# Gate logits in two row groups, and the gate's sums as two rounded products, one chunk later

**Profile.** How to read it: one execution, slowest core, us unless ns; L and a number is a source line. 1 busy time by engine, 2 the same in 40 slices (tenths; PEclk the granted TensorE clock), 3 DMA queues, 4 the chain that set the end, 5 groups by cost and what they waited for, 6 DMA issues and landing times.

```text
span 2152.3 us, 26694 instructions
## 1 busy us (share of the span) xinstructions
PE 2135.8 (99%) x11132; PEld 1816.0 (84%) x11132; DVE 1511.3 (70%) x1804; ACT 1008.6 (47%) x1151; POOL 15.9 (1%) x18
## 2 busy tenths in 40 slices
PE   7999999999999999999999999999999999999999
PEld 6888888888888888888887887888888888888887
DVE  4665566877777777777756656668777777777776
ACT  5765545443444344444456655454444443444342
POOL 0010000000000000000000000000000000000000
PEclk9999999999999999999999999999999999999999
DMA  6655455555555555555554544555555555565554
GB/s 207 204 166 157 137 176 177 181 191 199 192 195 185 187 196 194 178 196 195 192 173 157 176 141 153 176 177 181 190 196 196 191 192 186 188 202 186 186 196 137
DMA packets 293708, 391.90 MB, mean 182 GB/s; under 512 B 10944, under 2 KB 200180, under 8 KB 293588
## 3 DMA queue, kind: packets, MB, share of 16 engines
q1 hardware_dynamic: 293332, 390.00, 55.0%
q0 software_dynamic: 256, 0.20, 0.1%
HBM read 388.07 MB, written 2.10 MB: 181 GB/s over the span
## 4 chain that ended last, share of the span: by engine, by line
PE 99%; DMA 0%; ACT 0%; DVE 0%; SPq 0%; issue 0%; ACTq 0%
PE X L1365 15%; PE G L1365 15%; PE G L1306 13%; PE G L1308 12%; PE G L1307 12%; PE G L1368 8%; PE X L1368 8%; PE X L1306 4%; PE X L1308 4%; PE X L1307 4%; PE X L1639 1%; PE X L1569 0%; PE X L1347 0%; PE X L1629 0%; DMA xk<-in_x 0%; PE X L1574 0%
## 5 line engine op out<-in xcount | busy, mean ns | idle before, releaser
L829 DVE TENSOR_TENSOR lo<-raw,hi 128x2048 fp32r<-128x2048 f32 (+2 forms) x372 | 841.2, 2262 | 308.0 <-ACT hi L514 302.0
L514 ACT ACTIVATE hi<-raw 128x2048 fp32r<-128x2048 f32 (+2 forms) x372 | 704.2, 1894 | 612.8 <-PE G L1308 312.1
L1365 PE MATMUL G<-hx,hi 128*128 128x512 f32 x1408 | 442.5, 396 | 0.0
L1365 PE MATMUL X<-hx,hi 128*128 128x512 f32 x1408 | 442.2, 395 | 0.0
L1368 PEld LDWEIGHTS X<-hx,lo 128*128 128x128 f32 x1408 | 264.5, 188 | 62.5
L1368 PEld LDWEIGHTS G<-hx,lo 128*128 128x128 f32 x1408 | 264.5, 188 | 62.3
L1368 PE MATMUL G<-hx,lo 128*128 128x256 f32 x1408 | 276.6, 278 | 0.0
L1368 PE MATMUL X<-hx,lo 128*128 128x256 f32 x1408 | 276.6, 278 | 0.0
L1365 PEld LDWEIGHTS G<-hx,hi 128*128 128x128 f32 x1408 | 216.0, 189 | 1.7
L1365 PEld LDWEIGHTS X<-hx,hi 128*128 128x128 f32 x1408 | 214.3, 189 | 0.0
L1306 PE MATMUL G<-hi,hx 128*128 128x512 f32 (+1 forms) x512 | 200.8, 392 | 2.1 <-DVE lo L829 2.1
(11 more groups left out here) (250 smaller groups left out, 2197.0 us busy)
## 6 DMA issues: line engine op xcount, KB each, us to landing
raw<-in_w_up SPq DMA_DIRECT2D x176, 1024.0 KB, 5.1
raw<-in_w_down SPq DMA_DIRECT2D x88, 1024.0 KB, 5.1
raw<-in_w_in SPq DMA_DIRECT2D x56, 1024.0 KB, 5.2
raw<-in_w_out SPq DMA_DIRECT2D x32, 1024.0 KB, 5.0
raw<-in_w_uq SPq DMA_DIRECT2D x8, 768.0 KB, 4.5
raw<-in_w_in SPq DMA_DIRECT2D x8, 640.0 KB, 4.1
raw<-in_w_ukv SPq DMA_DIRECT2D x4, 1024.0 KB, 5.2
xk<-in_x SPq DMA_DIRECT2D x4, 512.0 KB, 11.5
```

Of the source, the lines that this page charges most:

```text
L514: act.activation(hi[:, k % SLOTS, 0:n], raw[:, k % SLOTS, 0:n], ACT.Copy).then_inc(hi_ready, 1)
L829: dve.tensor_tensor(lo[:, s, 0:n], raw[:, s, 0:n], hi[:, s, 0:n].bitcast(F32), ALU.subtract).then_inc(lo_ready, 1)
L1365: pe.matmul(bank2(un)[:, i, :], w_hi[:, at:at + P], hx[:, tile, :], start=tile == 0, stop=False)
```

**Starting point.**

- time, median of 3 runs: 2154.58 us
- lowest, highest: 2153.14, 2154.61 us
- the profiled execution: time, span: 2154.04 us, 2152.3 us
- TensorE (PE) busy: 2135.8 us, 99%
- VectorE (DVE) busy: 1511.3 us, 70%
- ScalarE (ACT) busy: 1008.6 us, 47%
- GpSimd (POOL) busy: 15.9 us, 1%
- mean DMA rate: 182 GB/s
- chain that ended last: PE 99%
- granted TensorE clock over the span: 1.0

**Reference program.**

```python
z = h @ w_in[l]
z_cq, z_ckv, z_kr, z_q, z_k, z_v, z_a, z_g = split_cols(z, IN_SPLITS)
...
log_a = jax.nn.log_sigmoid((z_a @ w_gate + b_gate).astype(jnp.float32)) / GATE_TAU
log_a = heads(log_a, GLA_DK)              # (head, chunk, 64 tokens, 128)
bcum = jnp.cumsum(log_a, axis=3)
bend = bcum[:, :, :, -1:, :]
k_dec = (k.astype(jnp.float32) * jnp.exp(bend - bcum)).astype(k.dtype)
u = jnp.einsum('bhncd,bhnce->nbhde', k_dec, v)
decay = jnp.exp(bend[:, :, :, 0, :]).transpose(2, 0, 1, 3)
```

**Change tried.** The 16 columns of `z_a` are turned so that the second token tile lands on partitions 32 to 47, beside the first on 0 to 15; the gate's weights and bias are loaded twice, to partitions 0 and 32, and each token tile's logits are a product over its own group of 32 rows. The logarithms `la` are rounded by ScalarE to `la_split[:, 0]`, and VectorE writes the rest to `la_split[:, 1]`. The sums are two rounded products each (with a rounded copy of the constants, `sum_of`) where each was one in plain floats. They stand after the second chunk of the gated queries where they stood after the first. On ScalarE the second half of the key squares now comes ahead of the exponentials of the sums. `half` and `sq` move to memory that `la_split` shares.

```diff
@@ allocation
+            half = plain.enter_context(nc.sbuf_tensor("half", [P, 2, 2, T], F32))
+            sq = plain.enter_context(nc.sbuf_tensor("sq", [P, 2, 2, T], F32))
...
+        la_split = sb("la_split", [P, 2, TT, GK_W], F32R)
+        sum_of = sb("sum_of", [P, P + 2], F32R)
...
-        half = sb("half", [P, 2, 2, T])
-        sq = sb("sq", [P, 2, 2, T])
@@ gpsimd
-                pool.dma_start(wg[0:RANK, :], t["w_gate"][l]).then_inc(gate_landed.sem, 16)
-                pool.dma_start(wg[RANK:RANK + 1, :], t["b_gate"][l:l + 1, :]).then_inc(gate_landed.sem, 16)
+
+                for at in (0, 32):
+                    pool.dma_start(wg[at:at + RANK, :], t["w_gate"][l]).then_inc(gate_landed.sem, 16)
+                    pool.dma_start(wg[at + RANK:at + RANK + 1, :], t["b_gate"][l:l + 1, :]).then_inc(gate_landed.sem, 16)
@@ scalar
                 split(l, 16)
+                act.wait_ge(gate_log.sem, gate_log.at(l, 1))
+                act.activation(la_split[:, 0, :, :], la, ACT.Copy).then_inc(log_high.sem, 1)
                 k_square(0)
                 split(l, 17)
+                k_square(1)
                 act.wait_ge(gate_sums.sem, gate_sums.at(l, 1))
                 act.activation(la, X[:, 2:4, :], ACT.Exp, scale=1.0 / TAU).then_inc(gate_decay.sem, 1)
                 act.activation(decay, X[:, 0, 0:16], ACT.Exp, scale=1.0 / TAU).then_inc(gate_decay.sem, 1)
-                k_square(1)
                 split(l, 18)
@@ vector
-            dve.memset(zm[0:32, :], 1.0).then_inc(zeroed, 1)
+            dve.memset(zm[0:64, :], 1.0).then_inc(zeroed, 1)
...
+            dve.tensor_copy(sum_of[:, 0:P], suf)
+            dve.tensor_copy(sum_of[:, P:P + 2], ind).then_inc(sums_rounded, 1)
...
-                dve.tensor_copy(zm[0:RANK, :], X[0:RANK, 3, 0:T]).then_inc(za_copied.sem, 1)
+                for b in range(TT):
+                    dve.tensor_copy(zm[32 * b:32 * b + RANK, 0:P], X[32 * b:32 * b + RANK, 3, b * P:(b + 1) * P]).then_inc(za_copied.sem, 1)
...
                 split(l, 16)
+                dve.wait_ge(log_high.sem, log_high.at(l, 1))
+                dve.tensor_tensor(la_split[:, 1, :, :], la, la_split[:, 0, :, :].bitcast(F32), ALU.subtract).then_inc(log_low.sem, 1)
                 split(l, 17)
@@ tensor
                 for b in range(TT):
-                    mm = pe.transpose(X[0:RANK, 3, b * P:(b + 1) * P], kra[:, b, ROPE:ROPE + RANK], ident)
+
+                    mm = pe.transpose(X[0:32 * b + RANK, 3, b * P:(b + 1) * P], kra[:, b, ROPE - 32 * b:ROPE + RANK], ident)
...
                 for b in range(TT):
-                    mm = pe.matmul(X[:, 2 + b, :], zm[0:RANK + 1, b * P:(b + 1) * P], wg[0:RANK + 1, :], start=True, stop=True)
+                    lanes = slice(32 * b, 32 * b + RANK + 1)
+                    mm = pe.matmul(X[:, 2 + b, :], zm[lanes, 0:P], wg[lanes, :], start=True, stop=True)
...
                 in_chunk(l, K_GQ, U_GQ, 0)
-                pe.wait_ge(gate_log.sem, gate_log.at(l, 1))
+                in_chunk(l, K_GQ, U_GQ, 1)
+                pe.wait_ge(log_low.sem, log_low.at(l, 1))
+                if l == 0:
+                    pe.wait_ge(sums_rounded, 1)
                 for b in range(TT):
-                    pe.matmul(X[:, 2 + b, :], suf, la[:, b, :], start=True, stop=True)
+                    for n in range(2):
+                        pe.matmul(X[:, 2 + b, :], sum_of[:, 0:P], la_split[:, n, b, :], start=n == 0, stop=n == 1)
                 for h in range(GH):
                     for b in range(TT):
-                        mm = pe.matmul(X[:, 0, 4 * h + 2 * b:4 * h + 2 * b + 2], la[:, b, h * GDK:(h + 1) * GDK], ind,
-                                       start=True, stop=True)
+                        for n in range(2):
+                            mm = pe.matmul(X[:, 0, 4 * h + 2 * b:4 * h + 2 * b + 2], la_split[:, n, b, h * GDK:(h + 1) * GDK],
+                                           sum_of[:, P:P + 2], start=n == 0, stop=n == 1)
                 mm.then_inc(gate_sums.sem, 1)
-                for q in range(1, 4):
+                for q in range(2, 4):
                     in_chunk(l, K_GQ, U_GQ, q)
```

More of the change, by code:

```diff
@@ L265, in trunk_program @@
         za_turned = signal("za_turned", 1)
-        za_copied = signal("za_copied", 1)
+        za_copied = signal("za_copied", 2)
         table_set = signal("table_set", 6)
-        gate_landed = signal("gate_landed", 32)
+        gate_landed = signal("gate_landed", 64)
         gate_logits = signal("gate_logits", 1)
@@ L272, in trunk_program @@
         gate_log = signal("gate_log", 1)
+        log_high = signal("log_high", 1)
+        log_low = signal("log_low", 1)
+        sums_rounded = semaphore("sums_rounded")
         gate_sums = signal("gate_sums", 1)
@@ L1444, in _ @@
                 pe.wait_ge(c_ready.sem, c_ready.at(l, 6))
-                pe.wait_ge(za_copied.sem, za_copied.at(l, 1))
-                pe.wait_ge(gate_landed.sem, gate_landed.at(l, 32))
+                pe.wait_ge(za_copied.sem, za_copied.at(l, 2))
+                pe.wait_ge(gate_landed.sem, gate_landed.at(l, 64))
                 for b in range(TT):
-                    mm = pe.matmul(X[:, 2 + b, :], zm[0:RANK + 1, b * P:(b + 1) * P], wg[0:RANK + 1, :], start=True, stop=True)
+                    lanes = slice(32 * b, 32 * b + RANK + 1)
+                    mm = pe.matmul(X[:, 2 + b, :], zm[lanes, 0:P], wg[lanes, :], start=True, stop=True)
                 mm.then_inc(gate_logits.sem, 1)
```

**After the run.** New time over old: 0.9985, so close to no change.

The changed kernel takes 2151.12 us (median of 22 runs, 2149.79 to 2152.34), the kernel before 2154.37 us (median of 22 runs, 2152.56 to 2155.44). The ratio is 0.9985, with a 95% interval of 0.9979 to 0.9991: 3.25 us less. The change is real and small: the ratio of the medians is inside the 0.2% that the forecast called "within", and the interval reaches just past it.

A forecast was written before the change was run, and what follows sets the result against it. The prediction took TensorE to bound the kernel, busy for 99% of the span. Its terms, 0.43 + 0.75 + 0.1 = 1.3 us a layer, 2.6 us in all, gave 2152.0 us, between 2149.7 and 2153.9 us.

The forecast's parts named there:

- the 0.2% that the forecast called "within": Whole kernel: time stays within 0.2% of the kernel before, chance 0.83; faster by more 0.13, slower by more 0.04.
- TensorE bounds the kernel: Whole kernel: TensorE is busy 99% of the span, without idle time around the gates; time taken from its stream is gained.
- The logits in two row groups: Gate logits, each layer: four passes take three steps of 0.43 us in place of four, 0.43 us less.
- The wide sums: Wide sums, each layer: four rounded products of 0.24 us replace four passes of 0.43 us, 0.75 us less.
- a change of precision: Each layer: leaving plain precision on one side may return 0.1 us more.
- The narrow sums: 16 narrow products, 0.11 us each, as long as their weight loads; as many afterwards with loads as large, no gain.
- The rival in which rounded weights load in half the time: Narrow products: they give 0.85 us a layer more, 2150.3 us in all; no chance of its own stated.
- No wait comes of the later sums, the copy and the subtraction: Gated queries' evacuation: ends about 3.1 us before the product needing its bank, so no wait despite added ScalarE and VectorE work.
- The prediction's slower outcome: Added work ahead of the gated queries' evacuation: wait of 3.8 us a layer, 2159.6 us; slower by over 0.2%, chance 0.04.

**Why the prediction held, and which step of it missed.**

The kernel gained 3.25 us (2154.37 to 2151.12 us, ratio 0.9985, 0.9979 to 0.9991). The prediction said 2.6 us less, 2152.0 us, within 0.2%. The change did stay within 0.2%, and the gain was 0.65 us larger. The main cause is TensorE's own stream, which never idles around the gates: in each of the two layers the stretch of the logits went from 1.91 to 1.06 us, because the two token tiles' passes run side by side in two row groups, and the wide sums (the products of 512 columns) went from 1.71 to 0.90 us, because four rounded passes of 0.23 us replace four plain ones of 0.43 us. That is 2 x (0.85 + 0.80) = 3.3 us.

- TensorE bounds the kernel and there is no idle time around the gates, so what leaves its stream is gained: right. No new wait is in the trace of the changed kernel, and 3.3 us of shorter stretches gave 3.25 us.
- The logits in two row groups take three steps of 0.43 us for four passes, 0.43 us less a layer: this step missed. It was sized at half of what it is worth. The stretch is 1.06 us, two steps and about 0.2 us around them, so 0.85 us less. With the logits' part of the change alone the stretch was 1.06 us too. With all of the change but both tiles in one group, at partitions 32 to 48, it was 1.91 us again. With the pair issued eight times, passes started in twos 7 ns apart, 0.43 us from one two to the next. The error was in reading the attention scores of the kernel before, where eight passes over 64 rows, four of 128 columns and four of 256, lie in two row groups. They take 0.86 us from the first start to the next large product, and with steps of 0.107 us for 128 columns this was read as eight steps. The starts of the single passes say otherwise: 182.604 and 182.610, 182.817 and 182.824, 182.929 and 182.935, 183.147 and 183.154 us. They come in twos, two twos of one step and two of two; that is six steps, 0.64 us, and 0.2 us for going into the small groups and out of them. A fixed cost was taken for two missing overlaps. The Trainium skill, "TensorE: Matmul & The Clock Gate", section "The mechanism", says that products at different row groups run concurrently, with starts about 4 ns apart. By that rule the logits would be two steps, and the trace agrees with it, with 7 ns.
- The wide sums gain 0.75 us a layer, and perhaps 0.1 us at a change of precision: the first part is right, with 0.81 us measured (the rounded products come 0.227 us apart, not 0.24 us). The second part isn't there. Once the narrow sums are done, a large product's start is followed by the next one's after 0.31 us before and 0.32 us now, and the whole way from the last large product ahead of the sums to the second one behind them is 0.81 us shorter, no more than the wide sums gave. So the sum was short by 0.43 us a layer at the logits and by 0.06 us at the wide sums, and the 0.1 us that isn't there brought the total closer by luck.
- The narrow sums (sixteen passes of two columns) gain nothing, as they are as long as their weight loads: right in the size. They take 1.70 us plain and 1.71 us rounded, 0.11 us apart in both, and weight loads are recorded for 1.70 us of either stretch; that the loads set the pace fits this and was not tested by itself. The rival in which rounded weights load in half the time, worth 1.7 us over the two layers, falls, as the passes came no closer. The Trainium skill, "TensorE: Matmul & The Clock Gate", section "LDWEIGHTS (loading the stationary operand)", has a load take its number of columns over 1.2, in ns. By that the estimate for 128 columns is 107 ns, and the trace agrees, with passes 112 ns apart.
- No wait comes of the later sums, the copy and the subtraction: right. The prediction's slower outcome, 2159.6 us with the added work holding up the evacuation of the gated queries, did not come. That evacuation ends 2.3 us before TensorE needs its bank. Before the change it was 3.2 us, which the prediction read as 3.1. VectorE's and ScalarE's added time, 3.1 and 1.4 us, cost nothing.
- What the prediction didn't weigh is what the later place of the sums is for. With the sums put back to where they stood, one chunk of the gated queries earlier, TensorE waits 1.1 us in each layer for VectorE's subtraction, and the kernel takes 2155.92 us (ratio to the kernel before 1.0012, 1.0003 to 1.0021). More than the whole gain is lost, 4.8 us. The waits are 2.2 us of it. In the profiled execution the clock then fell to half for 3.4 us in one layer, 1.7 us more. The mean granted clock was 0.997 to 0.999 in all ten executions of that kernel and 1.0 in all 22 of the changed one, so this was no accident of one execution; how the rest of the 4.8 us splits in those without a trace was not measured.

**What to carry to other kernels.**

Where TensorE is busy all the time, small products with few rows that stand side by side are worth putting into row groups of their own: two of them took the time of one here, 0.43 us for two passes side by side, and it cost a second copy of a small weight. When a cost is read from a group of short overlapping instructions, look at the starts of the single ones before counting steps, since a fixed entry and exit of 0.2 us looks like missing overlap. When a product is split into rounded parts, ask when the last part is ready: one chunk of distance in the order kept a wait of 1.1 us a layer away, and with that wait and the fall of the clock behind it the gain became a loss.

**What the runs showed of the hardware.**

Going from products over 128 rows to the logits' small row groups and back cost about 0.3 us beyond the passes' own steps. The step into the logits is 0.32 us (0.23 between large products), the first pass takes 0.53 us and not 0.43, and the last has about 0.1 us behind it as well. The numbers are the same with one group in use and with two. The Trainium skill, "TensorEngine Tiling (Array Packing)", section "Key Properties", says that changing the tiling mode drains TensorE, and these steps agree with it.

TensorE's clock fell after a short wait. An idle time of 0.94 us, with four wide products and sixteen products of two columns behind it, was followed by a granted clock of 0.51 for 3.4 us in one layer, and by no fall in the other, after the same wait. It also fell while TensorE was recorded as 100% busy: where the pair of logit products over 17 rows was issued eight times in a row, it fell to 0.50, 3.5 to 5.3 us into the stretch over the two layers and with one row group or two, so that a step of 0.43 us took 0.85 us. The single pair of logits, and sixteen narrow products without a wait ahead of them, left it at 1.00. So at the sums the fall came with the wait: with the same rounded products and no wait the mean granted clock was 1.0 in all 22 executions, and with the wait it was 0.997 to 0.999 in all ten. Whether the wait alone, without the narrow products, would have done it, no run shows.
